# Splitting the turned tokens into high and low parts by halves of k

**Profiler page.** How to read it: one execution, slowest core, us unless ns; L and a number is a source line. 1 busy time by engine, 2 the same in 40 slices (tenths; PEclk the granted TensorE clock), 3 DMA queues, 4 the chain that set the end, 5 groups by cost and what they waited for, 6 DMA issues and landing times. The chain is left out here.

```text
span 2412.6 us, 48509 instructions
## 1 busy us (share of the span) xinstructions
PE 2140.6 (89%) x13933; PEld 1868.1 (77%) x13934; DVE 1477.4 (61%) x2704; ACT 1292.0 (54%) x2476; POOL 773.7 (32%) x759
## 2 busy tenths in 40 slices
PE   5999999999999984999999933999989999999880
PEld 5999999999999973888888832878867777877770
DVE  6665556656655564766777743666656756666641
ACT  4655566556565662555555522655655655556541
POOL 2000000000000002333344423666655656665563
PEclk8999999999999996999999965999999999999995
DMA  7111111111111117334444317687899899889962
GB/s 171 36 35 35 35 49 47 35 43 35 35 35 35 43 36 208 140 140 147 148 149 147 139 53 218 164 231 206 215 286 272 227 282 255 206 227 295 255 149 78
DMA packets 265456, 334.05 MB, mean 138 GB/s; under 512 B 83762, under 2 KB 210738, under 8 KB 265331
## 3 DMA queue, kind: packets, MB, share of 16 engines
q1 hardware_dynamic: 209874, 219.84, 28.2%
q0 software_dynamic: 55472, 113.21, 19.3%
HBM read 262.76 MB, written 147.21 MB: 170 GB/s over the span
## 5 line engine op out<-in xcount | busy, mean ns | idle before, releaser
L110 PE MATMUL proj<-u_hi,w_lo 128*128 128x256 f32 x1792 | 524.1, 292 | 29.4 <-DVE u_lo L550 12.3
L111 PE MATMUL proj<-u_lo,w_hi 128*128 128x256 f32 x1792 | 508.2, 284 | 0.0
L112 PE MATMUL proj<-u_hi,w_hi 128*128 128x256 f32 x1792 | 508.1, 284 | 0.0
L110 PEld LDWEIGHTS proj<-u_hi,w_lo 128*128 128x128 f32 x1792 | 344.5, 192 | 47.1 <-issue 39.7
L111 PEld LDWEIGHTS proj<-u_lo,w_hi 128*128 128x128 f32 x1792 | 344.8, 192 | 1.2
L112 PEld LDWEIGHTS proj<-u_hi,w_hi 128*128 128x128 f32 x1792 | 344.6, 192 | 0.0
L840 POOL MEMSET unused<- 128x660 int32 x1 | 0.6, 647 | 900.8 <-POOLq L118 900.8
L110 PE MATMUL gu<-gu_hi,x_lo 128*128 (+1 forms) x680 | 275.5, 405 | 6.9 <-DVE gu_lo L1739 6.9
L112 PE MATMUL gu<-gu_hi,x_hi 128*128 (+1 forms) x680 | 268.5, 395 | 0.0
L111 PE MATMUL gu<-gu_lo,x_hi 128*128 (+1 forms) x680 | 266.6, 392 | 0.0
L1739 DVE TENSOR_TENSOR gu_lo<-gu_raw,gu_hi (+1 forms) x128 | 151.0, 1221 | 64.3 <-ACT gu_hi L1671 62.8
(11 more groups left out here) (334 smaller groups left out, 5017.0 us busy)
## 6 DMA issues: line engine op xcount, KB each, us to landing
gu_raw<-in_w_gate SPq DMA_DIRECT2D x32, 1024.0 KB
gu_raw<-in_w_up SPq DMA_DIRECT2D x32, 1024.0 KB
dn_raw<-in_w_down SPq DMA_DIRECT2D x32, 1024.0 KB
xt<-in_x SPq DMA_DIRECT2D x34, 512.0 KB, 4.7
mt<-mixT SPq DMA_DIRECT2D x34, 512.0 KB, 4.3
x_tile<-in_x SPq DMA_DIRECT2D x34, 512.0 KB, 5.0
h_rows<-h_tile SPq DMA_DIRECT2D x32, 512.0 KB, 4.1
u_rows<-u_tile SPq DMA_DIRECT2D x32, 512.0 KB, 2.7
```

Of the source, the lines that this page charges most:

```text
L110: pe.matmul(out, w_lo, x_hi, start=first, stop=False)
L111: pe.matmul(out, w_hi, x_lo, start=False, stop=False)
L112: return pe.matmul(out, w_hi, x_hi, start=False, stop=last)
```

**Starting point.**

- time, median of 3 runs: 2421.29 us
- the profiled execution: 2414.39 us, span 2412.6 us
- TensorE matmuls busy: 2140.6 us (89%)
- VectorE busy: 1477.4 us (61%)
- ScalarE busy: 1292.0 us (54%)
- first stage, 250 to 410 us: TensorE busy 158.02 us of 160.00, granted clock 1.00
- first stage, 468 to 900 us: TensorE busy 419.50 us of 432.00, granted clock 1.00

**Computes.**

```python
def rms_norm(x, g):
    xf = x.astype(jnp.float32)
    y = xf * lax.rsqrt(jnp.mean(xf * xf, axis=-1, keepdims=True) + EPS)
    return (y * g.astype(jnp.float32)).astype(x.dtype)
...
        u = rms_norm(h, norm1_g[l])
        proj = u @ w_in[l]
        xr, yr, q, k, v = jnp.split(proj, SPLITS, axis=-1)
        xc = causal_depthwise_conv(xr, conv_w[l], conv_b[l])
        rnn = rg_lru(xc, w_rg[l], b_rg[l], w_ig[l], b_ig[l], lru_lambda[l])
        rnn = (rnn * jax.nn.gelu(yr.astype(jnp.float32))).astype(h.dtype)
        att = sliding_window_attention(q, k, v, attn_sinks[l]).astype(h.dtype)
```

**Modification.** The copy and the subtraction of each turned tile are done in two halves of four `k` each, in the order half 0 of both tiles, then half 1 of both. The transposes signal after each half. The first projection of a group waits for the first half's low parts ahead of `k` = 0 and for the second half's ahead of `k` = 4; the wait for all of the low part at the group's start is gone.

```diff
+        UH = 2
+        KH = KD // UH
...
-        u_transposed = sig("u_transposed", TJ, TJ)
-        u_hi_done, u_lo_done = sig("u_hi_done", TJ, TJ), sig("u_lo_done", TJ, TJ)
+        u_transposed = sig("u_transposed", UH * TJ, UH * TJ)
+        u_hi_done, u_lo_done = sig("u_hi_done", UH * TJ, UH * TJ), sig("u_lo_done", UH * TJ, UH * TJ)
...
-                    u_transposed.wait(sp, g, j + 1 - TJ)
+                    u_transposed.wait(sp, g, UH * (j + 1 - TJ))
...
                 for k in range(KD):
                     ins = pe.transpose((tp, sc)[j][:, k], xt[:, j, k * P:(k + 1) * P], ident[:])
-                u_transposed.by(ins)
+                    if k % KH == KH - 1:
+                        u_transposed.by(ins)
...
                 for k in range(KD):
+                    if m == 0 and k % KH == 0:
+                        u_lo_done.wait(pe, g, (k // KH + 1 - UH) * TJ)
                     ins = product3(pe, bank[m % 2][:, 0:TOK], w_cols(w_hi, k, m), w_cols(w_lo, k, m),
...
             def group(g):
-                u_lo_done.wait(pe, g, 0)
...
-            def take_hi(g, j):
-                u_transposed.wait(a, g, j + 1)
-                u_hi_done.by(a.activation(u_hi[:, :, j * P:(j + 1) * P], (tp, sc)[j][:], ACT.Copy))
+            def take_hi(g, j, half):
+                u_transposed.wait(a, g, UH * j + half + 1)
+                ks = slice(KH * half, KH * half + KH)
+                u_hi_done.by(a.activation(u_hi[:, ks, j * P:(j + 1) * P], (tp, sc)[j][:, ks], ACT.Copy))
...
-                for j in range(TJ):
-                    take_hi(g, j)
+                for half in range(UH):
+                    for j in range(TJ):
+                        take_hi(g, j, half)
...
-            def take_lo(g, j):
-                u_hi_done.wait(v, g, j + 1)
-                u_lo_done.by(v.tensor_tensor(u_lo[:, :, j * P:(j + 1) * P], (tp, sc)[j][:],
-                                             u_hi[:, :, j * P:(j + 1) * P].bitcast(F32), ALU.subtract))
+            def take_lo(g, j, half):
+                u_hi_done.wait(v, g, TJ * half + j + 1)
+                ks = slice(KH * half, KH * half + KH)
+                u_lo_done.by(v.tensor_tensor(u_lo[:, ks, j * P:(j + 1) * P], (tp, sc)[j][:, ks],
+                                             u_hi[:, ks, j * P:(j + 1) * P].bitcast(F32), ALU.subtract))
...
-                for j in range(TJ):
-                    take_lo(g, j)
+                for half in range(UH):
+                    for j in range(TJ):
+                        take_lo(g, j, half)
```

More of the change, by code:

```diff
@@ L414, in _ @@
             rms(-1)
-            for j in range(TJ):
-                take_hi(-1, j)
+            for half in range(UH):
+                for j in range(TJ):
+                    take_hi(-1, j, half)
             for m in range(5):
@@ L567, in _ @@
             scale_x(-1)
-            for j in range(TJ):
-                take_lo(-1, j)
+            for half in range(UH):
+                for j in range(TJ):
+                    take_lo(-1, j, half)
             split_lo(0)
```

**Estimate beforehand.** TensorE was taken to bound the first stage, idle 0.82 us at each seam waiting for the low part. A gain of 0.7 us in 15 groups, 10.5 us, gave 2411 us, range 2406 to 2420.

**After the run.** Faster: a run takes 0.59% less time than it did.

The kernel after the change took 2408.06 us (median of 4 runs, 2406.03 to 2409.06), the kernel before 2421.75 us (median of 4, 2419.74 to 2424.88). The ratio is 0.9941, with a 95% interval of 0.9924 to 0.9958: 0.42% to 0.76% faster, or 10 to 18 us. The profiled execution took 2407.76 us, its span 2406.0 us.

The account below looks back on a forecast made before the run.

Parts of the forecast that it names:

- That the wait ends with halves: Seam between groups: first-half low parts done about 409.3 us, last near 410.5, so TensorE's 0.82 us idle time goes.
- The size, the step that missed: Gain at the seams between groups of the first stage: 0.7 us in 15 groups, 10.5 us.
- The cap by ScalarE: Third projection needs the bank ScalarE's first eviction frees; 1.0 us slack less 0.1 us caps gain near 0.9 us per group.
- The way to the other side: TensorE's issue around the loop's end takes as long as the wait; new wait and four instructions add 0.2 us a group: 2424 us.
- The first group: First group of the first stage gains nothing, as it waits for weights, whose splitting moves back by some 0.2 us.

**Why the prediction was right.**

The prediction was 2411 us, and the kernel took 2408.06 us instead of 2421.75. The main cause of the measured 13.7 us is TensorE's wait for the low part of the turned tokens at the end of each group. That wait made the distance from the last matmul of one group's last projection to the first matmul of the next 4.73 us; with the change it is 3.85 us. When only the need for the low part was taken out of the kernel before, and nothing was done in halves, the distance was 3.85 us too, and the last subtraction of the stage started at 881.4 us, against 881.0 with the change and 893.6 before. Fifteen times 0.88 us is 13.2 us. The first stage as a whole is 12.6 us shorter in the two traces, because the first group, which the change does not help, was 0.6 us longer in the trace after; the difference to the 13.7 us of the medians lies within their interval of 10 to 18 us.

**That the wait ends with halves.** The prediction said the low parts of the first half would be done near 409.3 us on the clock of the old trace and those of the second half near 410.5. The last matmuls of the old group stand at 406.33 us in the one trace and 401.58 in the other, so 4.75 us is to be added to the new one. There the low parts of the first half were complete at 404.53 us and those of the second at 405.73, on the old clock 404.53 + 4.75 = 409.28 and 405.73 + 4.75 = 410.48. The four subtractions took 0.69, 0.69, 0.68 and 0.68 us where 0.65 to 0.7 was said. The Trainium skill, "VectorE: DVE Perf Modes", section "The TRN2 errata — SBUF-src ops pay a fixed extra latency per instruction", gives (N+151)/0.96 ns for a float32 `tensor_tensor` add of N elements per partition. Worked out from that formula, as an estimate, 512 elements take 691 ns and 1024 take 1224 ns. This case's subtractions, which read one operand from PSUM, have medians of 686 ns and of 1215 to 1225 ns, within 1% of it.

**Both parts of the change were needed.** With the copies and subtractions in halves, but one wait for all of them at the start of a group, the distance was 4.28 us, half of the way, and the kernel 7.7 us (5.1 to 10.2) faster than before instead of 13.7.

**The size, the step that missed.** The estimate was 0.7 us in 15 groups, 10.5 us; measured were 0.88 us and 13.2 us. Two things were off. The prediction found 0.82 us of idle time, "perhaps a little more", and a cap of 0.9 us, and then added up 0.7 us, without a term that takes the rest away; the runs show none. And the 0.82 us is counted from the modelled end of the last attention product at 410.24, while a following matmul starts before the modelled end of the one ahead: after the change the attention products end at 404.41 + 1.09 = 405.50 us and the next matmul starts at 405.43. The 0.07 us of overlap is lost as long as the engine waits. The Trainium skill, "Perfetto Trace Analysis", section "Tensor Engine Instruction (MATMUL, LD_WEIGHTS)", says that the profile's end time of a matmul is an estimate from the instruction's size. These rows agree, as the modelled end of 405.50 us lies behind the next start at 405.43. So the seam is read here from start to start.

**The cap by ScalarE.** The prediction said that the third projection of a group needs the bank that ScalarE frees behind the first, and that this caps the gain near 0.9 us: about 1.0 us of slack, less 0.1 us for the added copies. The mechanism is right, and the slack was read 0.1 us too small: in the trace before, the bank is free at 415.80 us and the third projection starts at 416.91, not near 416.8. With the change ScalarE frees that bank at 411.12 us and the third projection starts at 411.29. In the run where ScalarE waited for whole turned tiles, the third projection started 0.05 us after the bank was free. So 0.17 - 0.05 = 0.12 us was left, and the cap comes out at 0.88 + 0.12 = 1.00 us, an estimate from these rows. The same run shows that it is close: ScalarE's work behind the copies came 0.44 us later, the third projection 0.32 us later and its second matmul 0.42 us later, with the seam unchanged, so that a group took 53.30 us instead of 52.88. That kernel was 3.6 us (1.2 to 6.0) faster than the kernel before, both timed in a later session, where the change brought 13.7; 6.3 us of this loss stand in the trace, and the rest is not explained. The early signal from the middle of the transposes thus keeps about half of the gain, not by an earlier first matmul but by keeping ScalarE from falling behind.

**The way to the other side.** It said that TensorE's own issue around the loop's end might take as long as the wait, and that the new wait inside the projection and the extra instructions might cost 0.2 us a group. Neither showed. The attention products start 405.43 - 404.41 = 1.02 us before the matmul behind them at the loop's end. In the middle of a group, where the gate product follows the same kind of product and no loop ends, it is 393.27 - 392.25 = 1.02 us as well. The two rows in question are (timeline of all engines, after the change):

```profile
392.25 1.09 PE L343 MATMUL ot<-pT,vb 128*64 128x256 f32 x8
...
393.27 1.13 PE L352 MATMUL gt<-xc,wg 128*128 128x256 f32 x4
```

At the new wait ahead of the fifth block of k, the starts stay 0.12 us apart (timeline of TensorE alone, after the change):

```profile
406.73 0.28 PE L111 MATMUL proj<-u_lo,w_hi 128*128 128x256 f32 x1
406.85 0.28 PE L112 MATMUL proj<-u_hi,w_hi 128*128 128x256 f32 x1
406.97 0.28 PE L110 MATMUL proj<-u_hi,w_lo 128*128 128x256 f32 x1
```

Two more copies a group made ScalarE's next work start 404.66 + 4.75 = 409.41 us on the old clock instead of 409.34: 0.07 us, where 0.1 was allowed.

**The first group.** The prediction said it gains nothing, and has its weight splitting 0.2 us later. It gained nothing, but the second part was wrong: the halves end earlier together, and the first weight subtraction started at 18.14 us instead of 18.63. This did not help either. The last short gap ahead of a weight load in the first group's projections ends at 63.84 us before and 64.42 us after. With the need for the low part taken out of the other 15 groups, and the first group as in the kernel before, it ends at 64.83 us. So that place moves by about 1 us from one execution to another.

**What to carry to other kernels.**

When the engine that bounds a stage waits at a seam for a chain of other engines, split the chain and the wait along the axis in which the waiting engine consumes: splitting the producers' work alone brought half here, 0.45 us a seam, and waiting by halves brought the other 0.43 us. Before counting such a gain, look one step further for the next engine that the same seam feeds, since a delay of 0.44 us on ScalarE took 0.42 us of the 0.88 us back. Read a gap of TensorE from start to start and beside the same pair of instructions elsewhere in the kernel; the idle time counted from a modelled end was 0.82 us where 0.88 us could be had.

**What the runs showed that was not expected.**

- A gap before TensorE's load was put down to `u_lo` (5.4 us in all) in one kernel and to issue in another, at the same 0.38 us, and in the second no `u_lo` was needed. The name of the releaser is inferred, and here a dependency that had been met 0.90 us before took the blame.
- After the change the attention products are followed by a gap of 0.38 to 0.39 us of the weight load both at the loop's end and in the middle of a group; its cause was not tested. The return of TensorE's loop added nothing to be seen.
- The part of the span behind the last subtraction, whose code is the same in these kernels, took 1519.0 us in the profiled execution before, 1525.0 after, 1526.4 with halves and a single wait for all of them, and 1522.1 with ScalarE starting only on whole turned tiles. A difference of a few us between two single spans is within that.
